# x loaded behind W_q, its transposes moved behind the query rows, two w_ada units moved to another buffer

## What was changed

SyncE's order becomes w_ada 1, 3 to 7 (0 and 2 are issued by ScalarE), W_q 0, x, W_k 0. The own rows' scale is made apart from that of the 512 rows. On TensorE the bias and the query rows come ahead of the transposes of x; those use three PSUM banks of their own and alternate with `queries_by_keys(0)`; both halves of the forget logits follow. Units 13 and 14 go aside, so the ring holds fewer units; unit 19 is issued ahead of W_pq 0; W_pq 3 is issued ahead of W_pq 1 (in two halves) and 2. `xn_hi` is laid out by blocks of width, so that half of W_pq 1 can overwrite it earlier.

```diff
-ASIDE = {3: 0, 4: 1, 5: 2, 6: 3, 11: 0, 12: 1, 20: 0, 21: 1, 22: 2, 23: 3}
+ASIDE = {3: 0, 4: 1, 5: 2, 6: 3, 11: 0, 12: 1, 13: 0, 14: 1, 20: 0, 21: 1, 22: 2, 23: 3}
...
-            load_ada(0)
+            for a in (1, 3, 4, 5, 6, 7):
+                load_ada(a)
+            load_q(0)
             for kb in range(TT):
                 sp.dma_start(xr[:, kb, :], x_in[:, kb, :]).then_inc(x_loaded[kb], 16)
-            for a in range(1, ADA1):
-                load_ada(a)
-            load_q(0)
             load_k(0)
...
             sp.dma_start(wv_fox[:, :, :], w_v[1]).then_inc(wv_loaded[1], 16)
-            for a in range(13, 16):
+            for a in range(15, 17):
                 load_ada(a)
             sp.wait_ge(qw_mm, 2 * KD)
             load_o(0)
-            for a in range(16, 19):
+            for a in (17, 13, 14, 18):
                 load_ada(a)
             sp.wait_ge(scores_mm, PASSES)
             load_o(2)
             load_o(3)
+            load_ada(19)
             sp.dma_start(w_pq0[:, :, :, :], w_pq[0]).then_inc(pq_loaded[0], 16)
             sp.wait_ge(g_mm, KD // 2)
             load_o(1)
-            load_ada(19)
             sp.wait_ge(turned, PASSES)
             sp.dma_start(keys_sb[:, :, :], keys).then_inc(keys_loaded, 16)
-            sp.wait_ge(g_mm, KD // 2 + KD)
-            for j in range(1, 3):
-                sp.dma_start(w_pq_sb[j][:, :, :, :], w_pq[j]).then_inc(pq_loaded[j], 16)
             sp.wait_ge(ada_step, 2 * LATE)
             sp.dma_start(w_pq_sb[3][:, :, :, :], w_pq[3]).then_inc(pq_loaded[3], 16)
+            for part in range(2):
+                sp.wait_ge(g_mm, KD // 2 + KD // 2 * (part + 1))
+                ks = slice(KD // 2 * part, KD // 2 * (part + 1))
+                sp.dma_start(w_pq1[:, ks, :, :], w_pq[1, :, ks]).then_inc(pq_loaded[1], 16)
+            sp.dma_start(w_pq2[:, :, :, :], w_pq[2]).then_inc(pq_loaded[2], 16)
...
# ScalarE
+            squares(0)
             query_rows_out(0)
+            squares(1)
             queries_apart(0)
-            qw_high(0)
+            for kb in range(2, TT):
+                squares(kb)
+            act.wait_ge(rms_ready, 2)
+            act.activation(rstd_x[:, 0:TT], rstd_x[:, 0:TT], ACT.Sqrt).then_inc(rstd_ready, 1)
+            for k in range(KD + 3):
+                if k < KD:
+                    keys_high(k)
+                if k >= 3:
+                    qw_high(0, k - 3)
...
             for d in range(KD):
                 values_out(0, d)
+            act.wait_ge(ada_step, 2 * 15)
             for n in range(TT, PASSES):
                 probs_high(n)
...
# TensorE
-            for k in range(KD):
-                keys_turned(k)
             pe.wait_ge(table_ready, 1)
...
+            query_rows_mm(0)
+            queries_turned(0)
             pe.wait_ge(rms_ready, 1)
+            pe.wait_ge(bias_lo_done, 1)
+            pe.wait_ge(rstd_diag_x_ready, 2)
+            for k in range(KD + 3):
+                if k < KD:
+                    keys_turned(k)
+                if k >= 3:
+                    queries_by_keys(0, k - 3)
             pe.wait_ge(xt_lo_done, KD)
-            forget_logits(0)
-            query_rows_mm(0)
-            forget_logits(1)
-            queries_turned(0)
+            for half in range(2):
+                forget_logits(half)
             for k in range(KD):
                 done = mm(ps[forget, 1, 0:1], wfl_sb[:, k, :], mod[:, 0, k:k + 1], start=(k == 0), stop=(k == KD - 1), skip_group_check=True)
             done.then_inc(fl_mm, 1)
-            queries_by_keys(0)
             scores(0)
```

More of the change, by code:

```diff
@@ L174, in build_layer @@
         xo = sb("xo", [P, HALF])
-        q_t, mask, cum_rows, cum_heads, spread, probs, ident_r, product, diag, gate2, x1_rows, keys_sb = region(
+        q_t, mask, cum_rows, cum_heads, spread, probs, ident_r, rstd_diag_x, product, diag, gate2, x1_rows, keys_sb = region(
             "turn", 14 * KB,
@@ L181, in build_layer @@
              (8 * KB + 512, "probs", [P, sum(P * (b + 1) for b in BLOCKS)], F32), (13 * KB + 512, "ident_r", [P, P], F32R)],
+            [(8 * KB + 512, "rstd_diag_x", [P, TT + 1, P], F32)],
             [(0, "product", [P, D], F32), (4 * KB, "diag", [P, DIAGS, max(GROUPS), OWN], F32), (8 * KB, "gate2", [P, HALF], F32),
@@ L188, in build_layer @@
             "rows", 32 * KB,
-            [(0, "xn_hi", [P, TT, D], F32R), (16 * KB, "xn_lo", [P, TT, D], F32R)],
+            [(0, "xn_hi", [P, KD, TT, P], F32R), (16 * KB, "xn_lo", [P, TT, D], F32R)],
             [(0, "h_own", [P, KD, OWN], F32), (2 * KB, "q_rows", [P, HALF], F32), (4 * KB, "bias_hi", [P, T], F32R),
@@ L196, in build_layer @@
         wfl_sb = vec[:, W_FL:].rearrange("p (k h) -> p k h", h=FOX_HEADS)
-        (silu_spread, square, table_sb, relb_rows, rstd_diag_x, lam_row, lam_prod, relb, relb_hl, table_r, heads_raw, mask_raw,
+        (silu_spread, square, table_sb, relb_rows, lam_row, lam_prod, relb, relb_hl, table_r, heads_raw, mask_raw,
          xt_hi, xt_lo, wq_diff, wk_diff, wq_fox, wk_fox, qw_hi, qw_lo,
@@ L206, in build_layer @@
             [(96 * KB, "silu_spread", [P, KD, P], F32), (100 * KB, "square", [P, D], F32), (104 * KB, "table_sb", [BIAS_ROWS, BIAS_LEN], F32),
-             (107 * KB, "relb_rows", [BIAS_ROWS, BLK, P], F32R), (115 * KB, "rstd_diag_x", [P, TT + 1, P], F32),
+             (107 * KB, "relb_rows", [BIAS_ROWS, BLK, P], F32R),
              (118 * KB, "lam_row", [P, 4, 64], F32), (119 * KB, "lam_prod", [P, 2, 64], F32), (120 * KB, "relb", [BIAS_ROWS, N_DIFF], F32),
@@ L304, in ada_loaded, with xt_bank @@
             return aside_loaded[ASIDE[a]] if a in ASIDE else a_loaded[ring_index(a) % A_SLOTS]
+        def xt_bank(k):
+            return (6, 0, 1)[k % 3]
         def qw_bank(i):
@@ L319, in load_ada @@
             def load_ada(a):
-                if a not in ASIDE and ring_index(a) >= A_SLOTS:
+                if a in (13, 14):
+                    sp.wait_ge(ada_step, 2 * (a - 1))
+                elif a not in ASIDE and ring_index(a) >= A_SLOTS:
                     before = next(b for b in range(a) if b not in ASIDE and ring_index(b) == ring_index(a) - A_SLOTS)
@@ L414, in _ @@
                     nc.gpsimd.tensor_copy(rows, relb_hl[:, u:u + 1].bitcast(F32).to_broadcast([BIAS_ROWS, BLK])).then_inc(relb_rows_ready, 1)
-            pool.wait_ge(x_loaded[TT - 1], 16)
+            pool.wait_ge(ada_step, 4)
             pool.dma_start(heads_raw[:, :, :], heads_in).then_inc(mask_loaded, 16)
@@ L449, in _ @@
         def _(act):
+            for a in (0, 2):
+                act.dma_start(ada_place(a), w_ada[a]).then_inc(ada_loaded(a), 16)
             act.wait_ge(vec_loaded, 16)
@@ L459, in _, with squares @@
             act.activation(silu_row[:, :], ps[:, 4:6, :].rearrange("p a n -> p (a n)"), ACT.Copy).then_inc(silu_row_ready, 1)
-            for kb in range(TT):
+            act.wait_ge(rms_ready, 1)
+            act.activation(rstd_x[:, TT:TT + 1], rstd_x[:, TT:TT + 1], ACT.Sqrt).then_inc(rstd_ready, 1)
+            def squares(kb):
                 act.wait_ge(x_loaded[kb], 16)
@@ L463, in _ @@
                 act.activation(square[:, :], xr[:, kb, :], ACT.Square, accum_out=square_sum[:, kb:kb + 1]).then_inc(squares_ready, 1)
[L464 to L465 removed]
             def keys_high(k):
                 act.wait_ge(xt_mm, k + 1)
[L468 removed]
+                act.activation(xt_hi[:, k, :], ps[:, xt_bank(k), :], ACT.Copy).then_inc(xt_hi_done, 1)
             def first_mods(k):
@@ L484, in _ @@
             for k in range(4):
-                keys_high(2 * k)
                 first_mods(k)
-                keys_high(2 * k + 1)
-            first_mods(4)
             act.wait_ge(bias_mm, 1)
             act.activation(bias_hi[:, :], ps[:, 6, :], ACT.Copy).then_inc(bias_hi_done, 1)
-            for k in range(5, KD):
+            for k in range(4, KD):
                 first_mods(k)
@@ L511, in queries_apart, with qw_high @@
                 done.then_inc(q_ready, 1)
-            def qw_high(g):
-                if g == 0:
+            def qw_high(g, k):
+                if k == 0 and g == 0:
                     act.wait_ge(table_ready, 4)
-                else:
+                elif k == 0:
                     act.wait_ge(scores_mm, TT)
-                for k in range(KD):
-                    act.wait_ge(qw_mm, KD * g + k + 1)
-                    act.activation(qw_hi[:, k, :, :].rearrange("p b c -> p (b c)"), ps[:, qw_bank(k), :], ACT.Copy,
-                                   scale=mod[:, 1, k:k + 1]).then_inc(qw_hi_done, 1)
+                act.wait_ge(qw_mm, KD * g + k + 1)
+                act.activation(qw_hi[:, k, :, :].rearrange("p b c -> p (b c)"), ps[:, qw_bank(k), :], ACT.Copy,
+                               scale=mod[:, 1, k:k + 1]).then_inc(qw_hi_done, 1)
             def softmax_exp(n):
@@ L541, in rows_high @@
             def rows_high(kb):
```

(79 more changed lines are left out.)

## What the kernel has to compute

```
mod = silu(c) @ w_ada + b_ada                   # 1024 -> 6 * 1024
sh1, sc1, gt1, sh2, sc2, gt2 = split(mod, 6)
h = rmsnorm(x, g_pre_mix) * (1 + sc1) + sh1
proj = h @ w_in                                 # q, k, v of two head groups, and the forget logits
# differential group, 4 heads: softmax(q k / 8 + T5 bias), causal; P0 - lam * P1; times V; rmsnorm
# forgetting group, 8 heads: softmax(q k / 8 + cum_q - cum_k), causal; times V
y = concat(o_d, o_f) @ w_o
x = x + gt1 * rmsnorm(y, g_post_mix)
h = rmsnorm(x, g_pre_ffn) * (1 + sc2) + sh2
# PEER: 8 heads; top 16 of 128 + 128 product keys; 128 experts per token
s = (h @ w_pq) . sub_keys ; ids, g = top16(s)
y = sum over picks of g * gelu(peer_u[id] . h) * peer_v[id]
x = x + gt2 * rmsnorm(y, g_post_ffn)
```

## Baseline

| | before |
|---|---|
| time, median of 3 runs | 395.02 us (394.81 to 396.79) |
| profiled execution: own time, span of its slowest core | 396.83 us, 395.0 us |
| PE, DVE, ACT, POOL busy | 64%, 60%, 24%, 20% |
| moved by DMA | 121.26 MB, mean 307 GB/s |
| chain that ended last: DMA, PE, DVE | 52%, 33%, 9% |

### One profiled run, no edit

How to read it: one execution, slowest core, us unless ns; L and a number is a source line. 1 busy time by engine, 2 the same in 40 slices (tenths; PEclk the granted TensorE clock), 3 DMA queues, 4 the chain that set the end, 5 groups by cost and what they waited for, 6 DMA issues and landing times.

```text
span 395.0 us, 4715 instructions; the slowest of 8 cores (385.0 to 395.0 us)
## 1 busy us (share of the span) xinstructions
PE 252.2 (64%) x1812; PEld 152.1 (39%) x1812; DVE 236.1 (60%) x556; ACT 94.0 (24%) x198; POOL 77.7 (20%) x104
## 2 busy tenths in 40 slices
PE   3076599998999999981093666506654155641664
PEld 1075149698998986370051411101111011110111
DVE  1269817778987413279756954794447953444443
ACT  3545318337344522220221100120001100000002
POOL 5161000000000000016232333213331233322000
PEclk9669779999999999997586966676666677567856
DMA  6999999999929994999999999999999999999990
GB/s 155 327 304 296 323 279 319 335 327 325 354 75 309 324 320 163 300 328 343 339 341 343 334 337 338 347 302 351 339 338 343 338 348 339 339 313 336 345 333 27
DMA packets 18390, 121.26 MB, mean 307 GB/s; under 512 B 2062, under 2 KB 2318, under 8 KB 5312
## 3 DMA queue, kind: packets, MB, share of 16 engines
q0 software_dynamic: 9616, 67.80, 50.9%
q1 hardware_dynamic: 8672, 53.03, 41.6%
q10 hardware_dynamic: 80, 0.13, 0.1%
HBM read 120.70 MB, written 0.26 MB: 306 GB/s over the span
## 4 chain that ended last, share of the span: by engine, by line
DMA 52%; PE 33%; DVE 9%; ACT 2%; issue 2%; POOL 1%; SPq 0%; POOLq 0%; DVEq 0%
DMA uv_rows<-in_peer_uv,ids 36%; DMA wq_diff<-in_w_q 9%; DMA uv_rows<-in_w_ada 8%; PE ps L1045 5%; PE ps L1342 5%; PE ps L1046 5%; PE ps L1047 5%; PE ps L1110 4%; DVE uv_rows L1003 3%; PE ps L1091 3%; PE ps L1191 2%; PE ps L1054 1%; PE ps L1178 1%; PE ps L1059 1%; DVE diag L1015 1%
## 5 line engine op out<-in xcount | busy, mean ns | idle before, releaser
L1342 PE MATMUL ps<-uv_rows,diag 128*64 128x512 f32 x256 | 92.2, 883 | 88.2 <-DVE diag L1015 88.1
L1003 DVE CUSTOM_DVE_ANT_0 uv_rows<-uv_rows,ps 128x1024 f32<-128x1024 f32 x64 | 77.3, 1220 | 71.4 <-DMA uv_rows<-in_peer_uv,ids 71.3
L442 POOL DMA_INDIRECT uv_rows<-in_peer_uv,ids x64 | 61.8, 965 | 274.4 <-DVE ids L985 151.1
L1342 PEld LDWEIGHTS ps<-uv_rows,diag 128*64 128x64 f32 x256 | 24.2, 200 | 153.4 <-DVE diag L1015 105.0
L686 DVE CUSTOM_DVE_ANT_0 a_raw<-a_raw,silu_row 128x1024 f32<-128x1024 f32 x28 | 33.9, 1253 | 15.2 <-DMA a_raw<-in_w_ada 10.6
L639 ACT ACTIVATE act_sb<-dots 128x4 f32<-128x4 f32 (+2 forms) x19 | 3.9, 207 | 155.8 <-DVE dots L1003 155.8
L1045 PE MATMUL ps<-xt_hi,qw_hi 128*128 128x512 f32 (+3 forms) x64 | 20.7, 323 | 0.0
L1046 PE MATMUL ps<-xt_lo,qw_hi 128*128 128x512 f32 (+3 forms) x64 | 20.5, 320 | 0.0
L1047 PE MATMUL ps<-xt_hi,qw_lo 128*128 128x512 f32 (+3 forms) x64 | 20.5, 320 | 0.0
L686 DVE CUSTOM_DVE_ANT_0 a_aside<-a_aside,silu_row 128x1024 f32<-128x1024 f32 x12 | 14.2, 1217 | 0.0
L780 DVE SCALAR_TENSOR_TENSOR qw_lo<-ps,mod,qw_hi 128x512 fp32r<-128x512 f32 x16 | 12.0, 751 | 2.1 <-ACT qw_hi L520 0.2
(11 more groups left out here) (274 smaller groups left out, 430.9 us busy)
## 6 DMA issues: line engine op xcount, KB each, us to landing
a_raw<-in_w_ada SPq DMA_DIRECT2D x14, 1024.0 KB, 18.2
w_pq<-in_w_pq SPq DMA_DIRECT2D x4, 2048.0 KB, 18.6
a_aside<-in_w_ada SPq DMA_DIRECT2D x6, 1024.0 KB, 24.3
wo_sb<-in_w_o SPq DMA_DIRECT2D x4, 1024.0 KB, 15.1
uv_rows<-in_w_ada SPq DMA_DIRECT2D x4, 1024.0 KB, 23.4
xr<-in_x_in SPq DMA_DIRECT2D x4, 512.0 KB, 14.0
wq_diff<-in_w_q SPq DMA_DIRECT2D x2, 1024.0 KB, 35.4
wk_diff<-in_w_k SPq DMA_DIRECT2D x2, 1024.0 KB, 42.7
```

What stands on the lines that cost most here:

```text
L442: pool.indirect_dma_start(uv_rows[:, n % UV_SLOTS, :], None, peer_uv, bass.IndirectOffsetOnAxis(ap=ids[:, n:n + 1], axis=0)).then_inc(uv_l ...
L1003: V.tensor_tensor_reduce(uv_rows[:, slot, 0:D], uv_rows[:, slot, 0:D], ps[:, 5:7, :].rearrange("p a n -> p (a n)"), 1.0, 0.0, ALU.mult, AL ...
L1342: done = mm(ps[half * OWN:(half + 1) * OWN, 0, :], diag[:, g % DIAGS, e, :], uv_rows[:, slot, D + half * HALF:D + (half + 1) * HALF], star ...
```

## Expected

Prediction: DMA, full but for two stretches (some 12 us idle), and TensorE's nearly unbroken chain to the output projection bound the kernel. 11.3 us lost less 10.7 us gained, about 0.5 us slower, gave 395.5 us, range 391.0 to 399.0 us.

## Timing with the edit

Slower: a run takes 2.7% more time than it did.

The change made the kernel slower: 407.0 us (median of 4 runs) against 395.19 us for the kernel before on the same chip, a ratio of 1.0274 with a 95% interval of 1.0245 to 1.0303, or 10.8 us. One of the four runs, 413.16 us, had cores of one die at a lower granted clock and is not in the ratio; the median of the other three is 406.79 us. The profiled execution has its slowest core at 405.0 us, against 395.0 us; I compare those two cores, and the eight cores where the mean matters.

A forecast was written before the change was run, and what follows sets the result against it.

The forecast's parts named there:

- 11.3 us lost on TensorE: TensorE's chain from W_q's arrival to the scores: its delay passes on to the first gather, 11 to 12 us later.
- 10.7 us gained on DMA: Late loads ahead of the first gather: 3.5 MB moved out of the gathers' way, at best.
- W_q comes earlier, the last of x at about 51 us, transposes from 54 us.: Early loads: with x behind W_q, x lands at about 51 us; squares, root and diagonal add some 3 us before transposes.
- The scores start 11 to 12 us later, and so does the first gather.: TensorE's chain: scores start at 76 to 77 us instead of 65.2 us, and the first gather is delayed equally.
- The terms that I had listed: TensorE from 54 us: transposes and queries by keys 7.4 us each, forget halves 4, VectorE 2.35, lower-clock start 1 to 3.
- VectorE's 2.35 us: VectorE's forget chain, 57.70 to 60.05 us in the kernel before, for which the scores wait; counted as 2.35 us.
- 3.5 MB, 10.7 us, could be out of the gathers' way at best.: DMA at 155 us: some 10.5 MB besides gathers to come, about 7 carried by 176.7 us at 331 GB/s, leaving 3.5.
- The change fills the two stretches.: DMA's two underused stretches, busy 0.12 over 8 us and 0.26 over 7 us, some 12 us idle, get filled.
- a queue that runs dry early: DMA queue before the delayed scores: runs dry since units 11 and 12 wait for the second query rows; no size given.

## Looking back

### Why the prediction was wrong

The main cause of the measured outcome is the new order of the early work, on TensorE above all. It puts the transposes of x, both halves of the forget logits and two waits between W_q's arrival and the first scores: 36.4 us where it was 17.2 us on the slowest cores, 36.7 us where it was 16.3 us in the mean of the eight. W_q's arrival 6.4 us earlier doesn't pay for that. The first gather came 15.65 us later on the slowest core (192.33 against 176.68 us) and 15.4 us in the mean. With this earlier half of the change alone the kernel took 409.07 us (ratio 1.0372); with the later half alone, the new order of the late loads, 391.03 us (0.9911). The two halves pull against each other, and the first is the larger.

The forecast was 395.5 us (391.0 to 399.0 us); 407.0 us were measured. It was a difference of two terms, 11.3 us lost on TensorE less 10.7 us gained on DMA. The two mechanisms were right, and both sizes were off towards the slower side: measured were 15.4 us lost and 5.8 us gained in the mean of the cores. The step that failed most is the gain on DMA, 4.9 us too large; the loss on TensorE was 4.1 us too small. (15.4 less 5.8 us is 9.6 us, less than the 11.8 us between the medians, since the profiled execution of the kernel before was some 2.4 us longer than others of it.)

- **"W_q comes earlier, the last of x at about 51 us, transposes from 54 us."** Right: W_q at 41.55 us, transposes from 53.86 us. The reason was only half right: I took the idle time before them as a wait for x. With x loaded first again TensorE idled the same 4.89 us, and only with the squares of x also put ahead of the query rows' copy on ScalarE was it gone (410.73 us became 403.98 us).
- **"The scores start 11 to 12 us later, and so does the first gather."** The second part failed. The scores started 12.8 us later on the slowest core. The terms that I had listed (54 us, 14.8, 4, 2.35 and 1 to 3 us) add up to 76.2 to 78.2 us, not to the 76 to 77 us that I wrote, and 77.99 us lies within them. But the delay grew to 15.6 us during the first pass of the scores, `scores(0)`, which took 8.9 instead of 6.1 us. I counted VectorE's 2.35 us as time only, and counted the lower clock only for the start of the transposes. Behind the idle 2.5 us right before the scores the granted clock was 0.50, the lower of TensorE's two levels: on six of eight cores `scores(0)` took 7.7 to 8.9 us. With that one wait moved behind the scores it took 6.1 us on all eight, and the kernel 400.91 instead of 407.0 us (ratio 1.0173 instead of 1.0274). So a wait put down at 2.35 us cost 5.3 us on the slowest core, and 4.3 us in the mean. The Trainium skill, "TensorE: Matmul & The Clock Gate", section "What's actually happening", says that the slow level is the default state and that activity releases it. The trace agrees: matmuls spaced 0.43 us became 0.23 us after 5.7 us of unbroken scores.
- **"3.5 MB, 10.7 us, could be out of the gathers' way at best."** This term was mis-sized: I used the bound as the gain. The rest of the kernel, from the first gather on, shrank by 5.6 us on the slowest core, and by 5.8 us in the mean (217.6 to 211.8 us). The MB were about right: DMA moved 212 us x 333 GB/s = 70.6 MB from 176 us on before, and 206 us x 327 GB/s = 67.4 MB from 192 us on after. The time was not. With little else in the queues DMA idled 2.8 us between 191 and 195 us, until the first gathers delivered, where it was full around the first gather before. The mean rate over the stretch was so 327 instead of 333 GB/s; 67.4 MB at 333 GB/s would have taken 202 us. The eight cores agree: 2.9 MB less in the mean are 8.7 us at 333 GB/s, and less 2.7 us of idle time that is 6.0 us, near the 5.8 us measured.
- **"The change fills the two stretches."** Half wrong. The stretch at 148 to 155 us was filled; that at 110 to 118 us moved to 131 to 139 us, since unit 18, first in SyncE's order there, still waits for VectorE to use unit 15. The forecast of a queue that runs dry early was right: 16 us at 76 to 92 us. It hardly mattered. With W_v's 4 MB loaded into it the kernel took 404.72 us (ratio 1.0261, interval overlapping the full change's), and DMA idled more later on.

The range failed with the sum: I let two terms, of which one was a bound and one left out the clock behind a wait, cancel to 0.5 us, and put only 4 us on the side where both errors lay.

What stays open: how the late loads got 3 MB further by the first gather while DMA's idle time is nearly the same. While busy, DMA moved 333 GB/s in the 52 us ahead of the first gather with the later half alone, and 316 GB/s in the last 21.7 us ahead of it in the kernel before; no run shows why. No run took apart the single steps (unit 19 ahead, W_pq 3 ahead, halves of W_pq 1, VectorE's order). Nor was it tried to take the transposes alone out of the chain; their 10 us are read from the trace.

### What to carry to other kernels

Mean DMA load over 90% doesn't say that every hole in it costs time. Look for the last event that opens the long transfer stage (here the first gather) and split the time there: delay of that event on one side, length of the rest on the other. The earlier half of the change moved the one number and the later half the other, and filling a hole of 16 us moved neither by more than 2 us.

Before work is put behind an operand that arrives late, check where it ran until now. The transposes had been free, in TensorE's wait for W_q; an operand 6 us earlier bought 19 us of work and waits in the chain.

A short wait in front of a long run of matmuls is to be priced with the clock: here 2.5 us cost 4.3 us in the mean of the cores and 5.3 us on the slowest. And a bound ("at best") doesn't belong in the sum as if it were the expected gain.

### What the hardware showed unexpectedly

- A wait of 2.51 us was enough to bring TensorE to the lower level on most cores, but not on all. In the full change `scores(0)` took 6.1 to 6.2 us on two cores, 7.7 to 7.8 us on two, and 8.8 to 8.9 us on four, with the same program. What ran just before the wait was 16 short instructions of one column (0.55 us). With the earlier half alone five of eight cores kept the full clock through the same wait. In the five kernels where TensorE idles 2.51 us ahead of `scores(0)`, it took over 7.5 us on 25 of 40 cores; in the three where it doesn't idle there, on none of 24.
- The span of a core less its first gather varies little within a kernel (215.4 to 218.3 us before; 218.3 us on cores 0 and 5, whose first gathers are 1.3 us apart). Of the 10 us between the shortest and the longest span before, 385.0 to 395.0 us, 5.3 us are there when the first query rows start (43.0 to 48.3 us), and 7.1 us at the first gather (169.6 to 176.7 us).
